# Two x tiles ahead of the eighth modulation megabyte, the first u product six groups behind the turns, two weight copies on POOL, and a new order of the first output projection

**Profiler page.** One profiled execution on the slowest core, in us unless ns is written; L12 is line 12 of the kernel. 1 busy time (PEld: TensorE's weight loads), 2 busy tenths in 40 slices (PEclk: granted clock), 3 DMA queues, 4 the chain that ended last, 5 costly groups with the idle time before them and its releaser, 6 DMA issues.

```text
span 1691.7 us, 21958 instructions
## 1 busy us (share of the span) xinstructions
PE 1626.0 (96%) x7933; PEld 1336.1 (79%) x7933; DVE 1379.7 (82%) x1089; ACT 1205.2 (71%) x1088; POOL 224.2 (13%) x155
## 2 busy tenths in 40 slices
PE   4999999998899899999999999999999999999995
PEld 1788788886687888888888888888888888888884
DVE  2767888789524799889898888898988989988896
ACT  3688878886213287777778777787777777877774
POOL 0400000003001320120210202102112021020010
PEclk6999999999899999999999999999999999999998
DMA  9324443433748399999999999999999999999995
GB/s 348 99 84 131 142 143 114 149 125 102 237 162 335 146 370 378 388 365 412 374 380 401 367 402 381 359 414 371 384 399 361 399 386 368 407 366 399 377 363 216
DMA packets 107655, 512.08 MB, mean 303 GB/s; under 512 B 11434, under 2 KB 37704, under 8 KB 56400
## 3 DMA queue, kind: packets, MB, share of 16 engines
q1 hardware_dynamic: 99968, 483.39, 73.3%
q0 software_dynamic: 7632, 27.92, 5.9%
HBM read 479.76 MB, written 31.52 MB: 302 GB/s over the span
## 4 chain that ended last, share of the span: by engine, by line
PE 88%; DVE 7%; SPq 2%; ACT 2%; issue 1%; DMA 1%; POOL 0%; DVEq 0%; ACTq 0%; POOLq 0%
PE psum L1603 14%; PE psum L1611 14%; PE psum L1605 14%; PE psum L1657 7%; PE psum L1659 7%; PE psum L1664 7%; PE psum L1333 6%; PE psum L1334 5%; PE psum L1335 5%; PE psum L1441 2%; PE psum L1644 2%; PE psum L1442 2%; PE psum L1443 2%; SPq L317 1%; DVE act_l L924 1%
## 5 line engine op out<-in xcount | busy, mean ns | idle before, releaser
L1219 DVE TENSOR_TENSOR part_l<-raw,part_h 128x2048 fp32r<-128x2048 f32 x381 | 849.8, 2287 | 58.3 <-ACT part_h L601 57.4
L601 ACT ACTIVATE part_h<-raw 128x2048 fp32r<-128x2048 f32 x384 | 720.7, 1917 | 154.7 <-PE psum L1611 83.8
L1603 PE MATMUL psum<-part_h,xgT_h 128*128 128x512 f32 x1024 | 284.2, 394 | 0.2 <-DVE xgT_l L1282 0.2
L1611 PE MATMUL psum<-part_l,xgT_h 128*128 128x512 f32 x1024 | 279.6, 390 | 0.0
L1605 PE MATMUL psum<-part_h,xgT_l 128*128 128x512 f32 x1024 | 279.2, 389 | 0.0
L1605 PEld LDWEIGHTS psum<-part_h,xgT_l 128*128 128x128 f32 x1024 | 192.2, 188 | 40.6
L1611 PEld LDWEIGHTS psum<-part_l,xgT_h 128*128 128x128 f32 x1024 | 192.2, 188 | 40.6
L1603 PEld LDWEIGHTS psum<-part_h,xgT_h 128*128 128x128 f32 x1024 | 189.3, 189 | 37.1 <-DVE xgT_l L1282 0.5
L1657 PE MATMUL psum<-part_h,hidT_h 128*128 128x512 f32 x512 | 157.7, 389 | 1.7 <-DVE hidT_l L1231 1.7
L1659 PE MATMUL psum<-part_h,hidT_l 128*128 128x512 f32 x512 | 157.6, 389 | 0.0
L1664 PE MATMUL psum<-part_l,hidT_h 128*128 128x512 f32 x512 | 136.8, 389 | 0.0
(11 more groups left out here) (286 smaller groups left out, 2223.5 us busy)
## 6 DMA issues: line engine op xcount, KB each, us to landing
raw<-in_exp_w_gate_dram SPq DMA_DIRECT2D x128, 1024.0 KB, 6.2
raw<-in_exp_w_up_dram SPq DMA_DIRECT2D x128, 1024.0 KB, 6.2
raw<-in_exp_w_down_dram SPq DMA_DIRECT2D x128, 1024.0 KB, 9.0
ada_piece<-in_ada_w_dram SPq DMA_DIRECT2D x16, 1024.0 KB, 6.4
ada_buf<-in_ada_w_dram SPq DMA_DIRECT2D x8, 1024.0 KB, 12.8
u_raw<-in_a_w_in_dram SPq DMA_DIRECT2D x10, 512.0 KB, 3.8
g_raw<-in_a_w_in_dram SPq DMA_DIRECT2D x10, 512.0 KB, 8.6
y_scr<-y_h POOLq DMA_DIRECT2D x10, 512.0 KB, 3.8
```

The source lines that it names most:

```text
L601: return nc.scalar.activation(dst, src, ACT.Identity)
L1219: v.tensor_tensor(part_l[slot][:], raw[slot][:], part_h[high][:].bitcast(F32), ALU.subtract).then_inc(sem["part_l_ready"], 1)
L1603: mm(dst, xgT_h[slot][:, i, :], wh[:, f, :], start=(i == 0), stop=False)
L1611: last = mm(dst, xgT_h[slot][:, i, :], wl[:, f, :], start=False, stop=(i == CHUNKS - 1))
```

**Timings so far.**

| what | value |
|---|---|
| median of 3 runs | 1693.26 us (1692.82 to 1693.41) |
| the profiled execution: its time, its span | 1693.48 us, 1691.7 us |
| PE, DVE, ACT, POOL busy, share of the span | 96%, 82%, 71%, 13% |
| TensorE busy and granted clock, 25 to 45 us | 9.72 of 20.00 us, 0.50 |
| TensorE busy and granted clock, 45 to 68 us | 20.95 of 23.00 us, 0.88 |
| TensorE busy and granted clock, 385 to 400 us | 9.83 of 15.00 us, 0.85 |
| TensorE busy and granted clock, 420 to 450 us | 21.64 of 30.00 us, 0.83 |
| first g product of the chain after the first u | 71.05 us |

**Computes.**

```python
mod = (silu_c @ ada_w[l] + ada_b[l]).reshape(x.shape[0], N_MOD, 1, D_MODEL)
h_lat = modulate(rms_norm(x, norm_mix_g[l]), mod[:, 0], mod[:, 1])
h_ctx = modulate(rms_norm(ctx, norm_mix_g[l]), mod_c[0], mod_c[1])
# rglru_mixer
z_lat = (h_lat @ w_in).astype(f32)
g_lat = z_lat[..., :D_RNN]
u_lat = centred_dwconv(z_lat[..., D_RNN:].reshape(bsz, rows, GRID_W, D_RNN), conv_w, conv_b)
u_ctx = centred_dwconv((h_ctx @ w_in[:, D_RNN:]).astype(f32), conv_w, conv_b)
...
y_lat = y_lat + diag_scan(jnp.exp(la_l), b_l, h_end, reverse)
out_lat = (jax.nn.gelu(g_lat) * y_lat).astype(h_lat.dtype) @ w_out
# the layer
x = x + mod[:, 2] * y_lat
h = modulate(rms_norm(x, norm_ffn_g[l]), mod[:, 3], mod[:, 4])
x = x + mod[:, 5] * expert_choice_ffn(h, router_w[l], exp_w_gate[l], exp_w_up[l], exp_w_down[l])
return rms_norm(x, final_g)
```

**Patch.** At the start: the ten small loads are issued by ScalarE's queue instead of SyncE's, ahead of the large ones. SyncE's order becomes modulation tiles 0 to 6, x tiles 0 and 1, modulation tile 7, x tiles 2 and 3, u, the other x and context tiles, then g. The statistics go in pairs of tiles, ScalarE squares later tiles between modulations, and VectorE scales them between its subtractions. The buffer hf has eight slots instead of four. The first u product runs six groups behind the turns for all three segments, so that the context's last six groups follow the last turn.

At the end of the mixer: of the output weights GpSimd copies tiles 0 and 1 and, between them, the ninth block's y; ScalarE copies tiles 2, 3 and 4 after the tenth block's roots. VectorE subtracts the tiles in a new order. The first projection does blocks 0 to 3 of both token tiles first, high and low, then the high parts of 4 to 8 with the low parts between as they come, and in the end the low parts of blocks 8 and 9. Counts of semaphores change from 3 to 5 to match (cut below).

```diff
@@ -103,7 +103,7 @@
     junk = place("junk", [P, D], F32, 191)
-    NH = 4
+    NH = 8
     hf = place("hf", [P, NH, HALF], F32, 110)
@@ -306,9 +306,6 @@
         def _(sp):
-            for dst, row, src, n in small:
-                sp.dma_start(dst[row:row + n, :], src).then_inc(sem["small_loaded"], 16)
             def load_ada1(k):
@@ -342,16 +339,19 @@
-            for k in range(KD):
+            for k in range(KD - 1):
                 load_ada1(k)
-                if k % 2:
-                    load_x(k // 2)
+            for t in range(2):
+                load_x(t)
+            load_ada1(KD - 1)
+            for t in range(2, 4):
+                load_x(t)
             load_u(0)
...
                 load_x(t)
-            load_g(0)
             for t in range(NT, NT + NCT):
                 load_x(t)
+            load_g(0)
             load_gate(0)
@@ -510,7 +510,12 @@
             pool.wait_ge(sem["scan_done"], 2 * (NB - 1))
-            for i in range(4):
+            for i in range(2):
+                if i == 1:
+                    pool.wait_ge(sem["y_done"], NB - 1)
+                    pool.wait_ge(sem["y_stored"], 32 * (NB - 2))
+                    pool.wait_ge(sem["y_h_ready"], NB - 2)
+                    nc.gpsimd.tensor_scalar(y_h[:], y[:], 1.0, 0.0, ALU.mult, ALU.add).then_inc(sem["y_h_ready"], 1)
                 pool.wait_ge(wo_loaded[i], 16)
@@ -600,6 +605,9 @@
+            for dst, row, src, n in small:
+                act.dma_start(dst[row:row + n, :], src).then_inc(sem["small_loaded"], 16)
             act.wait_ge(sem["vec_ready"], 1)
@@ -621,30 +629,56 @@
             nc.scalar.activation(soft[:, 2, :], soft[:, 1, :], ACT.Exp, scale=-1.0).then_inc(sem["exp_done"], 1)
-            for t in range(NT + NCT):
-                if t == 4:
-                    split_u(0)
+            def square(t):
                 act.wait_ge(x_loaded[t], 16)
...
                 act.wait_ge(sem["squares_done"], t + 1)
-                if t % 4 == 3 or t == NT + NCT - 1:
-                    lo = t - t % 4
-                    act.wait_ge(sem["ident_ready"], 2)
-                    nc.scalar.activation(stat[:, 1, lo:t + 1], stat[:, 0, lo:t + 1], ACT.Sqrt, scale=1.0 / D,
-                                         bias=eps[:]).then_inc(sem["rms_done"], 1)
-            act.wait_ge(sem["mod_col_ready"], 3)
-            for n, (g, k) in enumerate(groups):
-                lo, w = SEGS[g]
+            def root(lo, hi):
+                act.wait_ge(sem["ident_ready"], 2)
+                nc.scalar.activation(stat[:, 1, lo:hi], stat[:, 0, lo:hi], ACT.Sqrt, scale=1.0 / D,
+                                     bias=eps[:]).then_inc(sem["rms_done"], 1)
+            def modulate(n):
+                g, k = groups[n]
+                w = SEGS[g][1]
                 b = 1 if g == 2 else 0
+                if n == 0:
+                    act.wait_ge(sem["mod_col_ready"], 3)
                 act.wait_ge(sem["x_turned"], n + 1)
...
+            for lo in (0, 2):
+                square(lo)
+                square(lo + 1)
+                root(lo, lo + 2)
+            split_u(0)
+            square(4)
+            modulate(0)
+            modulate(1)
+            square(5)
+            root(4, 6)
+            modulate(2)
+            modulate(3)
+            square(6)
+            modulate(4)
+            square(7)
+            root(6, 8)
+            for n in range(5, KD):
+                modulate(n)
+            square(8)
+            square(9)
+            root(8, 10)
+            for n in range(KD, 2 * KD + 2):
+                modulate(n)
             split_g(0)
+            modulate(2 * KD + 2)
             split_gate(0)
+            for n in range(2 * KD + 3, len(groups)):
+                modulate(n)
@@ -685,7 +719,9 @@
                     roots(n)
-                    high_y(n - 1)
+                    for i in range(2, NB // 2):
+                        act.wait_ge(wo_loaded[i], 16)
+                        copy(act_h[:, 2 * i * D:(2 * i + 2) * D], wo_raw[i][:]).then_inc(sem["wo_h_last"], 1)
                 act.wait_ge(sem["g_done"], n + 1)
@@ -704,9 +740,6 @@
                 mixer_block(n)
-            act.wait_ge(wo_loaded[NB // 2 - 1], 16)
-            copy(act_h[:, (NB - 2) * D:NB * D], wo_raw[NB // 2 - 1][:]).then_inc(sem["wo_h_last"], 1)
             high_y(NB - 1)
@@ -903,7 +936,7 @@
-            normed(0, 4, 0)
+            normed(0, 2, 0)
             dve.wait_ge(sem["mod_turned"], 1)
@@ -915,19 +948,24 @@
                                        ALU.add, ALU.mult).then_inc(sem["mod_col_ready"], 1)
+            normed(2, 4, 1)
             split_u(0)
-            normed(4, 8, 1)
             dve.wait_ge(sem["mod_col_ready"], 3)
...
                                 ALU.subtract).then_inc(sem["hT_l_ready"], 1)
-                if n == 3:
-                    normed(8, 10, 2)
-            split_g(0)
-            split_gate(0)
+                if n == 1:
+                    normed(4, 6, 2)
+                elif n == 4:
+                    normed(6, 8, 3)
+                elif n == KD:
+                    normed(8, 10, 4)
+                elif n == 2 * KD + 3:
+                    split_g(0)
+                elif n == 2 * KD + 5:
+                    split_gate(0)
@@ -971,19 +1009,19 @@
                 if n == NB - 1:
-                    wo_low(0)
+                    low_y(n - 1)
                 for d in range(2):
...
                     if n == NB - 1:
-                        wo_low(1 + d)
+                        wo_low(d)
             def wo_low(i):
-                if i < NB // 2 - 1:
+                if i < 2:
                     dve.wait_ge(sem["wo_h_ready"], i + 1)
                 else:
-                    dve.wait_ge(sem["wo_h_last"], 1)
+                    dve.wait_ge(sem["wo_h_last"], i - 1)
                 cols = slice(2 * i * D, (2 * i + 2) * D)
@@ -1032,10 +1070,10 @@
             scan_input(NB - 1, 1)
-            low_y(NB - 2)
             scans(NB - 1)
+            wo_low(2)
+            low_y(NB - 1)
             wo_low(3)
-            low_y(NB - 1)
             wo_low(4)
...
@@ -1346,6 +1384,16 @@
+            def turn_group(n):
+                g, k = groups[n]
+                tiles = seg_tiles[g]
+                pe.wait_ge(sem["xn_ready"], tiles[-1] + 1)
+                if n >= 4:
+                    pe.wait_ge(sem["hf_ready"], n - 3)
+                for i, t in enumerate(tiles):
+                    last = nc.tensor.transpose(bank(4 + n % 4)[:, i * P:(i + 1) * P], xbuf[:, t, k * P:(k + 1) * P], ident[:])
+                last.then_inc(sem["x_turned"], 1)
             pe.wait_ge(sem["silu_ready"], 1)
@@ -1355,36 +1403,35 @@
             last.then_inc(sem["mod_turned"], 1)
-            for n, (g, k) in enumerate(groups):
-                tiles = seg_tiles[g]
-                pe.wait_ge(sem["xn_ready"], tiles[-1] + 1)
-                if n >= 4:
-                    pe.wait_ge(sem["hf_ready"], n - 3)
-                for i, t in enumerate(tiles):
-                    last = nc.tensor.transpose(bank(4 + n % 4)[:, i * P:(i + 1) * P], xbuf[:, t, k * P:(k + 1) * P], ident[:])
-                last.then_inc(sem["x_turned"], 1)
-                if g:
-                    lo, w = SEGS[g - 1]
-                    pe.wait_ge(sem["wu_l_ready"], 1)
-                    pe.wait_ge(sem["hT_l_ready"], n - KD + 1)
-                    wh, wl = wu_h[:, k, :], wu_l[:, k, :]
-                    mm(pu[:, lo:lo + w], wh, hT_h[:, k, lo:lo + w], start=(k == 0), stop=False)
-                    mm(pu[:, lo:lo + w], wl, hT_h[:, k, lo:lo + w], start=False, stop=False)
-                    mm(pu[:, lo:lo + w], wh, hT_l[:, k, lo:lo + w], start=False, stop=(k == KD - 1))
-            pe.wait_ge(sem["hf_ready"], len(groups))
-            pe.wait_ge(sem["mod_col_ready"], 1)
-            pe.wait_ge(sem["hT_l_ready"], len(groups))
-            def mixer_block(n, segs_done=0):
+            LAG = 6
+            def first_u(n):
+                g, k = groups[n]
+                lo, w = SEGS[g]
+                pe.wait_ge(sem["wu_l_ready"], 1)
+                pe.wait_ge(sem["hT_l_ready"], n + 1)
+                wh, wl = wu_h[:, k, :], wu_l[:, k, :]
+                mm(pu[:, lo:lo + w], wh, hT_h[:, k, lo:lo + w], start=(k == 0), stop=False)
+                mm(pu[:, lo:lo + w], wl, hT_h[:, k, lo:lo + w], start=False, stop=False)
+                return mm(pu[:, lo:lo + w], wh, hT_l[:, k, lo:lo + w], start=False, stop=(k == KD - 1))
+            for n in range(len(groups)):
+                turn_group(n)
+                if n >= LAG:
+                    first_u(n - LAG)
+            for n in range(len(groups) - LAG, len(groups)):
+                last = first_u(n)
+            last.then_inc(sem["u_done"], 1)
+            def mixer_block(n, u_found=False):
                 project = lambda out_ap, wh, wl, lo, w: three(out_ap, [
```

(70 more changed lines are left out.)

**Effect.** Change in run time: -0.56%.

The changed kernel took 1684.7 us (median of 5 runs, 1683.12 to 1685.43), beside 1693.41 us before (5 runs, 1692.82 to 1695.0). The ratio is 0.9944 with a 95% interval of 0.9933 to 0.9955, about 9.5 us less (the two medians differ by 8.7 us). The profiled execution of the changed kernel has a span of 1683.0 us.

A forecast was written before the change was run, and what follows sets the result against it. Two stretches where TensorE waits were taken as the bound: the start (loads, then VectorE's subtractions) and the mixer's end (VectorE's chain). 1693.3 - 7 - 6 = 1680.3 us; predicted 1680.5, 8 times in 10 between 1675.5 and 1687.5.

The forecast's parts named there:

- TensorE is full between the two stretches, so the start's gain is kept.: Mixer blocks between start and end: TensorE busy 236.00 of 236.00 us, so the start's saving should reach the end whole.
- Modulation starts near 34 us.: Start: small loads on another queue bring everything some 3.6 us earlier; modulation starts near 34 us instead of 44.69.
- VectorE's subtractions set the pace, ending near 62 us, and the context's u is then nearly done; gain 7 us.: Start: 24 subtractions take about 20 us, other VectorE work about 7; end near 62 instead of 67.7; gain 7 us.
- The slow way that I named: Start: TensorE's low clock lasts through the first u, ending at 77 instead of 71; about 1696.5 us; slower 0.03.
- VectorE's chain brings y about 5 us forward.: Mixer's end: two fewer GpSimd copies and one subtraction moved behind the scans bring y about 5 us forward.
- Fewer matmuls behind the last subtraction make the end worth 6 us.: Projection at mixer's end: fewer matmuls behind the last subtraction; TensorE's work from 398 us ends near 430; gain 6 us.
- Behind the end the time follows at full clock.: After the mixer's end: no term of its own; the sum 1693.3 - 7 - 6 takes both gains off the total whole.

**Why the prediction came out as it did.**

The main cause of the measured gain is the start: with the earlier loads, the interleaved statistics and u six groups behind the turns, but the old end of the mixer, the kernel took 1686.17 us beside 1694.6 before (ratio 0.9952), where both parts together have a ratio of 0.9944. How much each of these changes of the start brings was not separated, but for the distance of u: four groups instead of six made no clear difference (1684.37 us, ratio 0.9939). The new end alone brought 4.2 us (1690.19 us, ratio 0.9975). The forecast was 1680.5 us, with a range from 1675.5 to 1687.5 that holds the measured 1684.7; the direction was right and the size of the gain too large, 13 us against 9.5.

- *TensorE is full between the two stretches, so the start's gain is kept.* This held. With the start alone the first g product came 8.0 us earlier, the first residual 8.5 us (427.49 for 435.94), and the span was 8.6 us shorter.
- *Modulation starts near 34 us.* Measured 33.40 us for 44.69: it waits for the eighth modulation tile and four x tiles only, and the first tile is issued 3.65 us earlier.
- *VectorE's subtractions set the pace, ending near 62 us, and the context's u is then nearly done; gain 7 us.* The size held: the first g product began between 62.92 and 65.00 us in six executions with the new start (70.88 before), a gain of 5.9 to 8.0 us. The mechanism held in part. With both parts the subtractions ended at 64.20 us, later than forecast, and g followed 0.6 us behind them instead of 3.2. TensorE stood 3.77 us waiting for scaled tiles, which VectorE makes behind three subtractions in its queue, and then ran at a granted clock of 0.61 from 45 to 50 us; TensorE, not VectorE, was the pace to about 60 us, busy throughout from 45 us on while VectorE was busy 3.84, 2.78 and 2.97 of each 5 us. With u four groups behind instead of six the wait shrank to 1.34 us, the clock held, and g came at 63.98 us all the same, with VectorE full from 50 to 55 us. The slow way that I named, low clock through the whole of the first u, came about for some 5 us only.
- *VectorE's chain brings y about 5 us forward.* Right: from the first g product to the product that makes the tenth block's y it took 348.8 us with the new end in six executions, 353.5 and 353.6 with the old one in two. Some 4.2 us of it are products and a subtraction that GpSimd's copies slow less (i_fwd 1.48 us for 3.17, i_bwd 2.32 for 3.17, the first weight subtraction 2.28 for 3.99), 2.2 us are a subtraction moved behind the scans, and 1.7 us are lost again, since the low part of the ninth block's y took 2.90 us (1.22 when free) while GpSimd copied.
  The Trainium skill's page "SBUF — State Buffer", section "SBUF: two separate sides", says that VectorE operations with two SBUF inputs and GpSimd operations that read SBUF take turns on a shared pair of ports, whichever starts first holding it for a whole instruction; the trace agrees: i_bwd ended 1.34 us behind GpSimd's copy of y and that low part 1.06 us behind the copy of a weight tile, near the 1.48 and 1.22 us that they take when free.
- *Fewer matmuls behind the last subtraction make the end worth 6 us.* This is the step that failed. The term was 6 us and measured 4.7, all of it y's. TensorE's own work did become shorter where its clock held: with the new end alone the first residual came 6.3 us earlier (429.64 us for 435.94). But the next thing that TensorE needs is the third token tile's y, which is stored to DRAM and loaded back, and that tile's products came only 4.7 us earlier (434.13 for 438.83). They begin 14.3 to 15.8 us after y in all eight executions, old end and new, whether the first residual comes at 424.99 (both parts) or, as in a run with idle products ahead of that tile, at 422.26 us. Before, that load had landed just ahead of its use; with the new end TensorE waits 0.9 to 2.2 us for it where nothing fills the wait.
- *Behind the end the time follows at full clock.* This was assumed and is the larger miss. In the profiled execution with both parts, the routing from the search for the thresholds to a small product inside the first expert took 52.17 us instead of 49.92, for the product that counts the tokens' places took 1.67 us (1.01 before) and two thirds of an expert slice 1.82 and 1.91 us (1.20 and 1.07), at a granted clock of 0.56 and 0.54. In the execution with the new end alone and in that with u four groups behind, the clock fell at the third tile instead, behind its new wait, and the stretch from y to that search took 1.5 us more than before and 3.0 us more than with both parts. The sum of the shown pieces: 6.1 (start) + 4.7 (y) + 0.1 (y to the search) - 2.25 (routing) = 8.7 us, the difference of the spans (1691.7 - 1683.0). Beside the forecast's 7 and 6, the start is short by 0.9 us, the end by 1.3 and the routing by 2.25. An execution that lost clock neither at the third tile nor in the routing had a span of 1679.6 us, 12.1 us less than before, close to the 13 of the forecast; it had more idle products in the routing, but the median of that kernel was 1684.35 us.

Not settled is why the clock falls in one execution and not in the next. Idle products in the waits of the routing, before the third tile, and in both left the medians at 1684.35, 1683.6 and 1683.96 us (ratios 0.9936, 0.9942 and 0.9943 beside 0.9944 without them, none clear of the noise), and in the profiles of the last two the low clock turned up in the routing. The two parts alone sum to about 12 us where both together brought 9.5, but the intervals of the three ratios reach 1.5 to 2.3 us to either side, so that this difference is itself not certain.

The Trainium skill's page "TensorE: Matmul & The Clock Gate", section "What's actually happening", says that the same kernel has a different number of slow matmuls from one run to the next. The runs agree, here behind waits in mid-kernel: the same start, with waits of 3.77 and 3.78 us, went on at a clock of 0.61 and of 0.87 from 45 to 50 us in two executions (g at 64.78 and 63.64 us), and with one of 3.22 us at 1.00 (g at 62.92 us).

**What to carry to other kernels.**

When the end of a stage is shortened, look for the next input that goes through memory: here y's trip of some 15 us to the product that uses it stayed as it was, and the reordering of the products in front of it was worth nothing beyond what y itself gained. A forecast for a kernel in which TensorE waits should carry a term for the clock behind each wait: here waits of 0.9 to 3.8 us were followed by losses of 0 to 3 us. Earlier loads are worth only what the slowest chain behind them passes on: modulation began 11.3 us earlier, and 6 to 8 us arrived.

**What the runs showed of the hardware that was not expected.**

Ten small loads moved from SyncE's to ScalarE's queue landed later, although nothing was ahead of them in their queue: TensorE, their first user, waited for the last of them to 13.15 us, and to 5.70 us before. ScalarE's timeline of the changed kernel and of the kernel before, its first use of what TensorE made of them:

```profile
14.21 0.22 ACT L613 ACTIVATE silu_pad<-vec 128x16 f32<-128x16 f32 x1 [7.70 <-DVE vec L885]
```

```profile
6.77 0.22 ACT L605 ACTIVATE silu_pad<-vec 128x16 f32<-128x16 f32 x1 [4.09 <-DVE vec L852]
```

They were issued from 0.82 to 5.13 us and used at 14.21 us, 7.4 us later than before, beside seven 1 MB loads issued at the same time (375 GB/s from 0 to 25 us). It cost nothing that shows here: TensorE caught up on the modulation tiles and then waited 3.68 us for the eighth to land, which it multiplied from 26.21 us on.
